# Matrix memory of the later tiles: keys scaled one tile ahead, a head turned two heads on

### What does this kernel compute?

```python
def mlstm_chunk(carry, inp):
    C0, n0, m0 = carry
    q, k, v, ig, lf = inp
    ...
    w = jnp.exp(dmat - m[..., None])
    a = jnp.exp(inter - m)
    ws = w * jnp.einsum('bthd,bshd->bhts', q, k)
    num = jnp.einsum('bhts,bshv->bthv', ws, v) + jnp.einsum('bht,bthd,bhdv->bthv', a, q, C0)
    den = ws.sum(axis=-1) + a * jnp.einsum('bthd,bhd->bht', q, n0)
    h = num / jnp.maximum(jnp.abs(den), jnp.exp(-m)).transpose(0, 2, 1)[..., None]
    ...
    C = aL[..., None, None] * C0 + jnp.einsum('bhs,bshd,bshv->bhdv', wL, k, v)
...
    hb = (rms_norm(hb) * g_hb).reshape(bsz, L, B_WIDTH).astype(x.dtype) * jax.nn.sigmoid(bo)
```

### What was edited?

VectorE's scaling of the keys (`kw`) leaves the head of a tile's beat and is done for the next tile between this tile's products and its state update. The wait for the output product two tiles back moves with the products. TensorE turns a head's outputs after the first tile two heads on, instead of after the last tile one head on, with the turns of the last two heads after all tiles; ScalarE's scaling of the turned head moves from the first to the last tile of the head. The planned cost of a memory beat goes from 7 to 5.5.

```diff
--- before.py
+++ after.py
@@ -1459,8 +1459,9 @@
             if i:
                 pe.wait_ge(self.s.state_ready, self.past["state_ready"] + c)
             pe.matmul(ps[:, 2 + c % 2, 0:V1], self.qa[:, c % 2, :], self.C[:, h, :], start=False, stop=True).then_inc(self.s.num_ready, 1)
-            if h and i == NL - 1:
-                turn(h - 1)
+            if h >= 2 and i == 0:
+                turn(h - 2)
+        turn(BH - 2)
         turn(BH - 1)
         pe.wait_ge(self.s.hb_ready, self.past["hb_ready"] + BH)
         pe.wait_ge(self.s.state_ready, self.past["state_ready"] + self.MB)
@@ -1571,21 +1572,29 @@
         act.activation(self.hbT[:, h, lo:lo + self.NL * P], self.ps[:, 6, 0:self.NL * P], ACT.Copy,
                        scale=self.ghb[:, h:h + 1]).then_inc(self.s.hb_ready, 1)
 
-    def vector_memory(self, dve, c):
+    def vector_keys(self, dve, c):
         h, i = divmod(c, self.NL)
-        q, _, kb, _ = self.head[h % 2]
-        t = self.tiles[i]
+        kb, t = self.head[h % 2][2], self.tiles[i]
         if i == 0:
             dve.wait_ge(self.s.k_ready, self.past["k_ready"] + h + 1)
         if c >= 2:
             dve.wait_ge(self.s.upd_ready, self.past["upd_ready"] + c - 1)
+        dve.tensor_scalar(self.kw[:, c % 2, :], kb[:, i, :], self.cols[:, 1, t, h:h + 1], self.KS, ALU.mult, ALU.mult).then_inc(self.s.kw_ready, 1)
+
+    def vector_memory(self, dve, c):
+        h, i = divmod(c, self.NL)
+        q = self.head[h % 2][0]
+        if c == 0:
+            self.vector_keys(dve, 0)
+        if c >= 2:
             dve.wait_ge(self.s.num_ready, self.past["num_ready"] + c - 1)
-        dve.tensor_scalar(self.kw[:, c % 2, :], kb[:, i, :], self.cols[:, 1, t, h:h + 1], self.KS, ALU.mult, ALU.mult).then_inc(self.s.kw_ready, 1)
-        yield
         dve.wait_ge(self.s.w_ready, self.past["w_ready"] + c + 1)
         dve.wait_ge(self.s.at_ready, self.past["at_ready"] + c + 1)
         dve.tensor_tensor(self.wsT[:, c % 2, :], self.wT[:, c % 2, :], self.ps[:, c % 2, 2 * P:3 * P], ALU.mult).then_inc(self.s.ws_ready, 1)
         dve.tensor_tensor(self.qa[:, c % 2, :], q[:, i * P:(i + 1) * P], self.aT[:, c % 2, :], ALU.mult).then_inc(self.s.qa_ready, 1)
+        yield
+        if c + 1 < self.MB:
+            self.vector_keys(dve, c + 1)
         yield
         dve.wait_ge(self.s.upd_ready, self.past["upd_ready"] + c + 1)
         dve.wait_ge(self.s.num_ready, self.past["num_ready"] + c + 1)
@@ -2305,7 +2314,7 @@
             t = tiles[b % NL]
             beats.append((("attend", c), b, 0.9 * (t + 1) + 0.7, 0.4 + 0.14 * (t + 1), 2))
         for b in range(BH * NL):
-            beats.append((("memory", c), b, 7, 1.5, 4))
+            beats.append((("memory", c), b, 5.5, 1.5, 4))
         beats.append((("last", c), 0, 14, 1.5, 4))
         if c:
             beats += [(("stream", c), b, 11.0, 2.2, 3) for b in range(NB)]
@@ -2607,7 +2616,7 @@
                 if kind == "memory":
                     L.scalar_memory(act, n)
                     h, i = divmod(n, L.NL)
-                    if i == 0 and h >= 2:
+                    if i == L.NL - 1 and h >= 2:
                         L.scalar_gain(act, h - 2)
                 if kind == "last":
                     L.scalar_gain(act, BH - 2)
```

### Where does the old version spend its time?

One profiled execution on the slowest core, in us unless ns is written; L12 is line 12 of the kernel. 1 busy time (PEld: TensorE's weight loads), 2 busy tenths in 40 slices (PEclk: granted clock), 3 DMA queues, 4 the chain that ended last, 5 costly groups with the idle time before them and its releaser, 6 DMA issues.

```text
span 4369.4 us, 36478 instructions
## 1 busy us (share of the span) xinstructions
PE 3400.2 (78%) x11284; PEld 1990.7 (46%) x11284; DVE 3099.9 (71%) x6059; ACT 790.8 (18%) x1362; POOL 1825.7 (42%) x1558
## 2 busy tenths in 40 slices
PE   5766849878878397783898666898998989889880
PEld 2434445545446254452454455444444444444440
DVE  1143130156788888886689899788888888888896
ACT  1141020124113211232121244110000001101000
POOL 0000000045555566621223322566666666666674
PEclk8877979989999698895899777999999999999995
DMA  6201113288898899955777765999999999999996
GB/s 276 73 23 63 39 60 108 99 326 301 318 315 286 279 383 364 364 180 170 231 238 256 238 181 179 377 409 409 408 403 398 409 405 399 410 393 409 409 399 225
DMA packets 456964, 1224.53 MB, mean 280 GB/s; under 512 B 41189, under 2 KB 185973, under 8 KB 454717
## 3 DMA queue, kind: packets, MB, share of 16 engines
q0 software_dynamic: 221184, 805.40, 49.0%
q1 hardware_dynamic: 129040, 205.62, 13.5%
q10 hardware_dynamic: 106560, 211.35, 12.9%
HBM read 1159.89 MB, written 62.33 MB: 280 GB/s over the span
## 4 chain that ended last, share of the span: by engine, by line
DVE 26%; PE 22%; DMA 20%; issue 9%; POOL 4%; ACT 3%; SPq 1%; ACTq 0%; DVEq 0%; POOLq 0%
DMA expert_rows<-in_expert_u,expert_index 10%; PE ps_all L1960 10%; DVE expert_rows L2801 9%; POOL expert_rows L2570 4%; DMA expert_rows<-in_expert_v,expert_index 3%; DVE acc L2819 3%; PE ps_all L1159 2%; DVE keep L2232 2%; PE ps_all L1983 2%; DMA hT<-in_w_blk 2%; PE ps_all L1147 1%; PE ps_all L1409 1%; DMA x_rows<-side 1%; PE ps_all L1372 1%; DMA score_rows<-side 1%
## 5 line engine op out<-in xcount | busy, mean ns | idle before, releaser
L2570 POOL DMA_INDIRECT expert_rows<-in_expert_u,expert_index x768 | 891.4, 1161 | 1093.0 <-DVE acc L2819 407.4
L2570 POOL DMA_INDIRECT expert_rows<-in_expert_v,expert_index x768 | 922.8, 1202 | 816.1 <-DVE dots L2801 471.8
L2819 DVE SCALAR_TENSOR_TENSOR acc<-expert_rows,weights,acc 128x1024 f32<-128x1024 f32 x756 | 943.4, 1287 | 128.1 <-DMA expert_rows<-in_expert_v,expert_index 125.2
L2801 DVE CUSTOM_DVE_ANT_0 expert_rows<-expert_rows,h_rows_sb 128x1024 f32<-128x1024 f32 x768 | 916.5, 1221 | 75.3 <-DMA expert_rows<-in_expert_u,expert_index 66.8
L2279 PE MATMUL ps_all<-branchT,side 128*128 128x512 f32 x1536 | 732.3, 629 | 136.4 <-DVE side L2244 134.3
L2270 PE MATMUL ps_all<-hT,branchT 128*128 128x384 f32 x2048 | 682.6, 487 | 13.7 <-DMA branchT<-in_expert_uT 13.7
L1960 PE MATMUL ps_all<-hT,side 128*128 128x384 f32 x1600 | 551.5, 502 | 57.2 <-ACT hT L2041 18.5
L2279 PEld LDWEIGHTS ps_all<-branchT,side 128*128 128x128 f32 x1536 | 304.6, 202 | 525.3 <-issue 340.4
L2270 PEld LDWEIGHTS ps_all<-hT,branchT 128*128 128x128 f32 x2048 | 389.8, 190 | 312.3 <-issue 74.8
L1960 PEld LDWEIGHTS ps_all<-hT,side 128*128 128x128 f32 x1600 | 311.5, 196 | 279.1 <-ACT hT L2041 19.1
L2259 PE MATMUL ps_all<-keep 128*128 128x128 f32 x768 | 147.1, 361 | 82.8 <-DVE keep L2232 53.3
(11 more groups left out here) (384 smaller groups left out, 3831.9 us busy)
## 6 DMA issues: line engine op xcount, KB each, us to landing
branchT<-in_expert_uT ACTq DMA_DIRECT2D x128, 512.0 KB, 7.2
branchT<-in_expert_vj ACTq DMA_DIRECT2D x128, 512.0 KB, 9.7
side<-in_w_blk SPq DMA_DIRECT2D x60, 512.0 KB, 5.5
w_mod_ring<-in_w_mod SPq DMA_DIRECT2D x12, 2048.0 KB, 17.3
gate_rows<-branchT ACTq DMA_DIRECT2D x12, 2048.0 KB, 10.4
keep<-gate_rows ACTq DMA_DIRECT2D x32, 768.0 KB, 12.6
side<-in_w_oT SPq DMA_DIRECT2D x24, 512.0 KB, 4.3
side<-in_w_pqT SPq DMA_DIRECT2D x24, 512.0 KB, 5.9
```

What stands on the lines that cost most here:

```text
L2570: pool.indirect_dma_start(rows[:, r % ROWS, :], None, io[table], bass.IndirectOffsetOnAxis(ap=eidx[:, q % 3, k:k + 1], axis=0)).then_inc(r ...
L2801: dve.tensor_tensor_reduce(rows[:, r % ROWS, :], rows[:, r % ROWS, :], h2[:, :], 1.0, 0.0, ALU.mult, ALU.add, dot[:, j, k:k + 1]).then_inc ...
L2819: dve.scalar_tensor_tensor(own, rows[:, r % ROWS, :], wgt[:, j, k:k + 1], own, ALU.mult, ALU.add).then_inc(row_used, 1)
```

### How fast was the old version?

| | before |
|---|---|
| median of 3 runs | 4363.56 us (4359.86 to 4365.23) |
| the profiled execution's own time | 4371.27 us |
| its span | 4369.4 us |
| PE busy | 3400.2 us (78%) |
| DVE busy | 3099.9 us (71%) |
| ACT busy | 790.8 us (18%) |
| POOL busy | 1825.7 us (42%) |
| mean HBM and DMA traffic | 280 GB/s |
| first and last `wsT` product of the later tiles | 1410.6 and 2031.3 us |

### What was expected?

No engine was taken as full in the memory stretches; VectorE's expert rows set the pace. From 4363.6 us, 10 us of saved waits and 2 us from the plan gave 4352 us, 8 in 10 within 4334 to 4369.

### What happened to the run time?

Run time stayed within half a per cent, up by 0.45%.

The changed kernel took 4383.32 us (median of 13 runs, 4367.56 to 4392.13) against 4363.56 us. The ratio is 1.0045, 95% interval 1.0034 to 1.0056: slower by about 20 us. The prediction was 4352 us, faster, with a range of 4334 to 4369: wrong in direction and range. Executions of one kernel differ by up to 31 us here and a trace shows one of them, so a few us between two traces are read with care.

What follows compares the result with a forecast made beforehand.

Steps and rivals of the forecast that it cites:

- The step that failed: Later side work: the plan puts it 30 us earlier, displaced expert rows run at the end; counted as 2 us gained.
- the DMA-full stretch: Stretch where DMA runs at 1.02; claimed to keep its bytes under the change.
- An earlier reading: Later tiles' memory stretches: VectorE's expert rows, one each 1.3 to 1.6 us, set the pace of the stage.
- Ten us: Memory tiles: later turns and earlier key scaling save 10 us of VectorE's 27.6 us of waits.
- the three memory steps: Where VectorE waits in the memory tiles: 9.1, 15.9 and 2.6 us over 20 tiles, 27.6 us together before.
- The way to the other side: Memory tiles and final stretch: 1.5 us more wait per tile, end 11 us longer, about 4395 us; slower had chance 0.16.

### Why was the prediction wrong?

**The main cause.** The loss comes from the planned cost, which moved 16 expert rows (VectorE's passes over gathered rows, about 1.2 us each) from beside other work to the end of the kernel, where they run nearly alone (TensorE works 8 of the last 137 us). The change has two parts, a new order of steps and a planned cost of 5.5 instead of 7 for each of the 20 memory tiles. The cost alone, in the old order, made the kernel 1.0082 times as long (1.0054 to 1.011); the new order alone, with the cost left at 7, made it 0.9979 (0.9962 to 0.9997). Together 1.0045, 20 us slower. The cost is not a duration that the chip reads: in this kernel's code it decides beside which expert rows each later piece of side work is dealt. Thirty us less of it dealt the first and the last of the dense experts (the large products for three of the tiles, which are the last of the side work) one half unit, 16 rows, earlier. So when the dense experts started, 624 expert rows were done instead of 640. The side work took hardly less time for that: 1836 us from the first expert row to the first dense product, 1843 before. The 16 rows were done later: from the first dense product to the end took 1645 us instead of 1615, of which 21 us lie after the last dense expert (137 for 116 us, with 20 us more of VectorE's work in it) and 9 in the dense stretch (1508 for 1499 us, DMA full at 402 to 404 GB/s). With the memory tiles still dealt at 5.5 but the 30 us put back just behind them, the rows were 640 again and the ratio 0.9986 (0.9969 to 1.0003). Over all eight kernels measured, the end behind the last dense expert took 129 to 137 us with the last expert dealt as in the changed kernel, 109 to 116 one half unit later, and 84 two later.

**The step that failed.** The prediction saw that the plan moves expert rows to the end, and put it at a gain of 2 us, because DMA's share of 0.65 at the end, against 0.84 in the memory stage, seemed to say that little is lost. That compares the places by DMA, which is full in neither. At the end the time goes with VectorE's work: 20 us more of it came with an end 21 us longer. In the place that the rows leave, side work sets the time: taking 16 rows out of the stretch of 1800 us to the dense experts moved its length by 6 us only (948 for 954), while DMA ran at 213 GB/s and VectorE's work there fell by 28 us, most of which became idle time. With the memory tiles still at 5.5 and the 16 rows back in it, it took 943 us. So in these traces the changed kernel has 30 us more from the first dense product on, against some 7 saved before it. The term by itself, the change of cost alone, measured a loss of about 36 us in the old order (1.0082) and about 29 in the new (1.0045 against 0.9979), not a gain of 2. That the DMA-full stretch keeps its bytes was right: 846 gathers in both.

An earlier reading was off too. The prediction had an expert row every 1.3 to 1.6 us in the memory stretches. Its own rows show 41 gathers in 85 us and 17 in 70 us, and VectorE's passes over expert rows there are as many: one every 2.1 and 4.1 us. A pass lasts about 1.2 us, so the expert rows did not set the pace there, a sign that rows taken away would save little.

**What was right in part.** Ten us were expected of the new order; alone it gave about 9 us (0.0021 of 4361; the interval allows 1 to 17). The place was only in part as argued. In the changed kernel TensorE's idle time before the turns did fall, from 54.1 to 25.3 us between 1300 and 2100 us, and before the update product from 45.4 to 4.0 us, but before the output product it rose from 28.5 to 79.7 us: most of the wait was handed on to the next step, which still needs VectorE's products. With the order alone the three were 37.0, 2.4 and 86.7 us. VectorE's own waits at the three memory steps were 27.6 us before and 23.6 with the order alone. Four of the nine us can be seen there, where ten were expected; where the others come from, the traces do not show, so that the sizes agree is in part luck. At the planned cost of 5.5 the order's gain is larger and more of it can be seen: these waits were 42.3 us in the old order and 29.7 in the new, 13 of the some 16 us between 1.0082 and 1.0045.

**The way to the other side.** The prediction's strongest rival was 30 us of new waits at the tiles plus 11 us from a longer end, 4395 us. Its 1.5 us of wait for each tile did not follow from what it cited: 15.9 us over 20 tiles are 0.8 us each. The waits came to 29.7 us for 27.6, 2 us more, because the new order takes off what the denser plan adds: with the order kept, the cost of 5.5 added 6 us to them (23.6 to 29.7), and in the old order 15 (27.6 to 42.3). The longer end is the main part, and larger: the rows moved there cost about their full VectorE time, about 20 us for 16 rows, not only the share in which VectorE is idle.

**What stays open.** The reverse step is no gain either: at a cost of 8.5, 656 rows were done before the dense experts and 1585 us came after (1609 at 7), but 1878 us before (1839 at 7), ratio 1.0030. Why 16 rows more cost about 39 us there while 16 fewer save only 3 is shown as a fact, not traced to one wait. Why the dense stretch takes 9 us longer in both kernels that lose the 16 rows (1508 and 1510 for 1499) was not isolated. The cost alone loses 0.8% in the old order and near 0.7% in the new; the intervals allow the two to be one, and the 15 and 6 us of added waits would fit a difference. In the changed kernel the second chunk's 8 memory tiles are all dealt to one half unit; how much of the 6 us comes from that, no run isolates. With the 30 us put back only just ahead of the dense experts, the 16 rows were back too, but the ratio was 1.0015 (1.0002 to 1.0028), and why it did not come down to 0.9986 is not traced.

### What carries over to other kernels?

When background work is dealt beside a paced main loop by planned costs, a cost is a scheduling decision for everything behind it. Before a cost is changed, ask for each stretch which of the two sets its time: 16 rows taken from a stretch that the side work bounds saved at most a few us here and cost about 20 behind the last of the side work. An edit that shortens a step should be tried with its planned cost unchanged first; here that alone gave a small gain, 0.9979 of the time.

### What did the runs show that was not expected?

The memory tiles themselves did finish sooner, and it did not carry through. In the new order, going from a cost of 7 to 5.5, the first chunk's 12 took 69 us instead of 76 and the second's 8 took 65 instead of 67 (first to last product), yet the dense experts came only 3 us sooner after the first expert row (1836 for 1839 us). And of the three costs tried in the new order the middle one is best: 5.5, 7 and 8.5 gave 1.0045, 0.9979 and 1.0030.
